# Value pages fetched and multiplied between the steps of the key tiles

## The chip, the cores and the metric

The kernel is one program on the 8 cores of one Trainium2 chip, in two dies of four (cores 0 to 3 and 4 to 7). The metric is the device time in microseconds of the slowest core. Each core has TensorE (PE), VectorE (DVE), ScalarE (ACT) and GpSimd (POOL), and a queue SP that issues DMAs. No data passes between cores.

## The reference, cut to what matters

The step is a two-layer decoder trunk for a prompt of 1024 tokens and 8 samples with 4 new tokens each. Layer 0 is a pooling mixer, layer 1 attention with a forget term. For the sample the attention reads 32 pages of 128 cached keys and values:

```python
def rms_norm(x, g):
    xf = x.astype(F32)
    y = xf * lax.rsqrt(jnp.mean(xf * xf, axis=-1, keepdims=True) + RMS_EPS)

# sample: c_past = lp - reversed cumsum of lp over 4096 rows, per head; c_new = cumsum(logf)
s = jnp.einsum('bqhd,bkhd->bhqk', qb, k) * scale
s = s + jnp.swapaxes(cqb, 1, 2)[..., :, None] - ckT[:, :, None, :]
s = jnp.where((kpos[None, :] <= qpb[:, None])[None, None], s, -jnp.inf)
p = jax.nn.softmax(s, axis=-1)
return jnp.einsum('bhqk,bkhd->bqhd', p.astype(v.dtype), v)
# then y = (o * silu(z)) @ w_out, x = x + y, final rms_norm
```

The softmax of a sample row runs over 4096 cached keys and the new ones.

## The kernel before, in words

Core c owns 128 prompt tokens (block c) and sample c. Every core computes layer 0 and all keys and values of the prompt up to its block (padded to the same length), so all cores do the same work. `CH` is the list of weight chunks in order: kinds u, z, m, o (mixer), v, q, g, k (attention inputs) and w (output). For each chunk SP loads w_raw (512 KB at most), ACT casts it to w_hi (`high`), POOL or DVE forms w_lo = w_raw - w_hi (`low`), and TensorE multiplies three times (high*high, high*low, low*high) through `row_step`, line 730, nine matmuls for each of eight k. A tile's result sits in one of two halves of PSUM and VectorE drains it. A chunk is loaded into its slot when the slot's chunk before it has been multiplied.

Five programs, written out by hand, are the order of the work; semaphores join them.

Start: ACT writes h_hi(k), the squares go to POOL (`square_sum`, line 524), DVE writes h_lo(k) (`norm_low`, line 1113). Behind k = 4 to 7 DVE runs four scans each (`page_sums`, line 1148), running sums of the sample's log forget values. Then come the norm sums on PE (line 778), the pool tiles (`pool_tile`, lines 1163 to 1195) and `page_decay`. The decay rows go to a buffer in HBM.

Units: between value tiles TensorE multiplies queries with key rows of four pages (`unit_scores`, line 842), which POOL's indirect DMAs have fetched (line 553) and DVE has transposed (line 1430); DVE copies the scores to s_sb (line 1435).

Key tiles: eight row tiles of kind k (line 730) make the prompt's keys. Their weights alternate between two slots. After the fourth DVE adds decays, loaded into d_sb, to all sample scores and takes a maximum.

Head loop: rounds f = 0 to 8, two heads of the prompt each. A round has scores (lines 920 to 928), the maximum (DVE, 1493), exp (ACT, 662), the normalised p (DVE, 1500), turns of p on PE (964) and their copies (ACT 667, DVE 1504), values (978) and the gate (1509). The sample's work is in between: scores with the new tokens (987), one maximum over old and new (1478 to 1489), exp (675), turns of the probabilities (`sample_turn`, 1001) with their copies to pt_s (681), and from round 1 on five pages a round (`sample_page`, 1016). POOL fetches the pages (583) into eight buffers from the end of the key tiles on. The new tokens and the sums are added in round 7 (1025, 1029), DVE divides (1519 to 1523) and PE turns o_n (1061).

Output: eight tiles (line 759) with the w chunks, whose casts are in rounds 6 to 8, then the final norm.

## Time and profile before

| | us |
|---|---|
| median of 3 runs (range) | 1093.97 (1093.43 to 1102.17) |
| profiled execution, its time | 1095.73 |
| its span, slowest core (core 1) | 1093.9 |
| fastest core (core 6) | 1061.7 |
| TensorE busy | 1023.8 (94%) |
| VectorE busy | 568.3 (52%) |
| GpSimd busy | 329.9 (30%) |
| ScalarE busy | 204.0 (19%) |

A span runs from a core's first instruction to its last. Matmul ends are modelled and overlap with the next start, so distances are best read from start to start. Times in rows are from the core's own start. "Idle before" names what the engine waited for; "issue" means that the profile shows nothing that it waited for.

### The profile page before, as it was taken

The numbers are of one execution on the slowest core, as the hardware profiler recorded it, in microseconds if no ns is written. First come the engines' busy times: TensorE is split into PE (matmuls) and PEld (weight loads), VectorE is DVE, ScalarE is ACT, GpSimd is POOL, SyncE is SP. The second block draws the span as 40 slices with busy tenths as digits, with TensorE's granted clock in tenths as the row PEclk, the third lists the DMA queues.
The fourth block names the chain that finished last, engine by engine and source line by source line (L and its number), as shares of the span: only waits on it lengthen the run. The fifth ranks groups of instructions, "written<-read, shape, count | busy, mean of one in ns | idle before, by whom it ended". The sixth has DMA issues, their size and how long they took to land.

```text
span 1093.9 us, 16188 instructions; the slowest of 8 cores (1061.7 to 1093.9 us)
## 1 busy us (share of the span) xinstructions
PE 1023.8 (94%) x7258; PEld 973.1 (89%) x7258; DVE 568.3 (52%) x766; ACT 204.0 (19%) x253; POOL 329.9 (30%) x185
## 2 busy tenths in 40 slices
PE   5799999999999999999999998986999999998886
PEld 4799999999999999999999998986999999954456
DVE  5795335582336583336683438367466522044465
ACT  6311101002111002111011117143000001033242
POOL 5521313112213203122112128345444411134333
PEclk9899999999999999999999999698999999989898
DMA  8112111111111112021011112065377611187540
GB/s 252 30 30 50 47 49 58 49 30 58 40 58 58 30 30 67 30 77 40 29 49 49 31 68 68 1 173 152 100 234 229 193 40 59 39 213 233 174 171 21
DMA packets 29151, 93.29 MB, mean 85 GB/s; under 512 B 3413, under 2 KB 5749, under 8 KB 29050
## 3 DMA queue, kind: packets, MB, share of 16 engines
q1 hardware_dynamic: 19322, 58.22, 17.7%
q0 software_dynamic: 9328, 33.84, 10.6%
q8 instruction: 57, 0.93, 0.3%
q10 hardware_dynamic: 432, 0.19, 0.1%
q14 instruction: 12, 0.10, 0.0%
HBM read 90.04 MB, written 2.20 MB: 84 GB/s over the span
## 4 chain that ended last, share of the span: by engine, by line
PE 83%; DVE 9%; issue 1%; ACT 1%; another core or an unknown queue 1%; DVEq 0%
PE ps L730 62%; PE ps L759 3%; PE ps L806 3%; PE ps L807 3%; PE ps L808 3%; DVE hl L1113 2%; PE ps L920 2%; PE ps L842 1%; PE ps L978 1%; PE ps L1016 1%; PE ps L964 1%; PE ps L928 1%; DVE x L1221 1%; DVE pp_nm L1493 1%
## 5 line engine op out<-in xcount | busy, mean ns | idle before, releaser
L517 POOL TENSOR_TENSOR w_lo<-w_raw,w_hi 128x1024 fp32r<-128x1024 f32 (+2 forms) x98 | 222.3, 2277 | 608.2 <-ACT w_hi L592 608.0
L730 PE MATMUL ps<-hl,w_hi 128*128 128x344 f32 (+1 forms) x1920 | 359.7, 323 | 22.0 <-DVE hl L1113 19.5
L730 PEld LDWEIGHTS ps<-hl,w_hi 128*128 128x128 f32 x1920 | 315.0, 190 | 24.8 <-issue 14.8
L730 PE MATMUL ps<-hl,w_lo 128*128 128x344 f32 (+1 forms) x960 | 205.2, 322 | 0.0
L592 ACT CAST w_hi<-w_raw 128x1024 fp32r<-128x1024 f32 (+2 forms) x105 | 101.3, 973 | 477.0 <-DMA w_raw<-in_weights 446.9
L730 PEld LDWEIGHTS ps<-hl,w_lo 128*128 128x128 f32 x960 | 162.5, 190 | 0.0
L1221 DVE TENSOR_TENSOR x<-x,ps 128x1032 f32<-128x1032 f32 x64 | 78.5, 1228 | 69.9 <-PE ps L730 69.5
L806 PE MATMUL ps<-w_hi,hl 128*128 128x256 f32 (+1 forms) x288 | 85.6, 297 | 5.2 <-DVE hl L1113 4.8
L730 PE MATMUL ps<-y_hi,w_hi 128*128 128x344 f32 (+1 forms) x384 | 81.3, 320 | 2.9 <-DVE t L1208 1.6
L807 PE MATMUL ps<-w_lo,hl 128*128 128x256 f32 (+1 forms) x288 | 84.0, 292 | 0.0
L808 PE MATMUL ps<-w_hi,hl 128*128 128x256 f32 (+1 forms) x288 | 83.8, 291 | 0.0
L730 PE MATMUL ps<-y_lo,w_hi 128*128 128x344 f32 (+1 forms) x384 | 81.1, 320 | 0.0
L730 PE MATMUL ps<-y_hi,w_lo 128*128 128x344 f32 (+1 forms) x384 | 81.0, 319 | 0.0
L1202 DVE TENSOR_TENSOR t<-ps,r_bc 128x1032 f32<-128x1032 f32 x16 | 19.7, 1232 | 94.7 <-PE ps L730 94.7
L730 PEld LDWEIGHTS ps<-y_hi,w_hi 128*128 128x128 f32 x384 | 63.7, 188 | 4.0 <-DVE x L1221 2.1
L730 PEld LDWEIGHTS ps<-y_hi,w_lo 128*128 128x128 f32 x384 | 64.1, 188 | 0.0
L730 PEld LDWEIGHTS ps<-y_lo,w_hi 128*128 128x128 f32 x384 | 63.9, 188 | 0.0
L806 PEld LDWEIGHTS ps<-w_hi,hl 128*128 128x128 f32 x288 | 56.7, 197 | 7.7 <-issue 4.8
L633 ACT ACTIVATE t<-t 128x1032 f32<-128x1032 f32 x16 | 17.1, 1067 | 229.8 <-DVE t L1202 229.8
L808 PEld LDWEIGHTS ps<-w_hi,hl 128*128 128x128 f32 x288 | 56.8, 197 | 0.0
L807 PEld LDWEIGHTS ps<-w_lo,hl 128*128 128x128 f32 x288 | 56.8, 197 | 0.0
L1208 DVE SCALAR_TENSOR_TENSOR t<-ps,par,t 128x1032 f32<-128x1032 f32 x16 | 20.7, 1291 | 66.3 <-PE ps L730 66.3
(208 smaller groups left out, 1287.1 us busy)
## 6 DMA issues: line engine op xcount, KB each, us to landing
w_raw<-in_weights SPq DMA_DIRECT2D x86, 512.0 KB, 5.6
x<-in_x_t SPq DMA_DIRECT2D x8, 516.0 KB, 15.1
w_raw<-in_weights SPq DMA_DIRECT2D x16, 256.0 KB
d_sb<-decay SPq DMA_DIRECT2D x2, 512.0 KB, 6.9
w_raw<-in_weights SPq DMA_DIRECT2D x2, 408.0 KB
out_k<-k_all SPq DMA_DIRECT2D x1, 528.0 KB
out_y<-out_g SPq DMA_DIRECT2D x2, 264.0 KB, 2.1
k_raw<-in_cache_k,k_idx POOLq DMA_INDIRECT x32, 7.0
```

Source lines behind the costliest of these rows:

```text
L517: nc.gpsimd.tensor_tensor(w_lo[s][:, 0:width], w_raw[s][:, 0:width], w_hi[s][:, 0:width].bitcast(F32), ALU.subtract).then_inc(pool_wl, 1)
L592: nc.scalar.copy(w_hi[s][:, 0:width], w_raw[s][:, 0:width]).then_inc(act_wh, 1)
L730: mm = nc.tensor.matmul(out, w, a[b], start=first and i == 0, stop=last and i == 2)
L759: mm = nc.tensor.matmul(ps[:, 3 * half, 0:2 * OWN].rearrange("p (h t) -> p h t", h=2), w[:, c], both(k), start=k == 0 and w is w_hi[s], st ...
L806: nc.tensor.matmul(out, high, w_hi[s][:, c], start=k == 0, stop=False)
L807: nc.tensor.matmul(out, high, w_lo[s][:, c], start=False, stop=False)
L808: mm = nc.tensor.matmul(out, low, w_hi[s][:, c], start=False, stop=k == KT - 1)
L920: nc.tensor.matmul(ps[:, score_bank(r) + b, :], q_t[rows, f, 0:P], k_all[rows, f, 512 * b:512 * b + 512], start=True, stop=False, tile_pos ...
L1113: V.scalar_tensor_tensor(h_lo[:, k, :], x[:, k, :], par[:, W_G + KT * n + k:W_G + KT * n + k + 1], h_hi[:, k, :].bitcast(F32), ALU.mult, A ...
L1202: freed(V.tensor_tensor(thirds(t2[:, 0:T]), half_ps(TILE[key][0]), thirds(r_bc[:, :]), ALU.mult), key)
L1208: freed(V.scalar_tensor_tensor(thirds(t1[:, 0:T]), half_ps(TILE[key][0]), par[:, col:col + 1], thirds(t2[:, 0:T]), ALU.mult, ALU.mult), key)
L1221: freed(V.tensor_tensor(row, row, half_ps(TILE[key][0]), ALU.add), key)
```

## The change

1. The scans of the log forget values stand behind the four pool tiles of group 0 (four scans each), and the product with the triangle that uses their totals behind the tile z0.
2. The decay rows are laid out anew and go straight into s_sb, one load of 1 MB that SP issues behind chunk q3; the unit's scores are added to them (two operations a unit) and a maximum for each unit is kept. So the sample's maximum over old keys is there when the units end. Exp follows during the key tiles.
3. `key_tile`: behind every second step of the key tiles 2 to 7 stands a page, 24 in all; three turns stand in tile 2 and one behind tile 1. Their copies go back into s_sb. The other eight pages are in rounds 0 to 3, two each. The pages have eight buffers at new places, five of them free during the key tiles, and POOL fetches them between the low parts of the key chunks.
4. New tokens: their own scores (s_nw), a second maximum joined with the first, and a factor st_a = exp(first maximum's term - joined one's) for the old part, whose product DVE saves in round 3 (o_1); new part and sums in round 4, o_n turned in round 5.
5. w chunks: six have slots that are free when the key tiles end, and are cast in rounds 1 to 6; two wait for the last scores and the last page.

```diff
@@ slots
-    slot += [rest[1], rest[0], a, b] + [SLOTS + 2 + n for n in range(KT - 4)]
+    slot += [rest[1], rest[0]] + [SLOTS + 2 + n for n in range(KT - 4)] + [a, b]
...
+    slot = [p % 5 for p in range(20)] + [0, 1, 4, 0, 1, 4, 5, 6, 7, 0, 1, 5]
...
@@ SP
-                if CH[n] == ("k", 0, 1):
-
-                    wait_done(sp, ("v", 3, "t", 2))
-                    sp.wait_ge(st_dec, 16)
-                    for hh in range(2):
-                        src = decay[8 * hh:8 * hh + 8].rearrange("c g u k -> (c g) (u k)")
-                        sp.dma_start(d_sb[:, hh, :], src.unsqueeze(1).to_broadcast([32, NQ, PAST // 4])).then_inc(ld_d, 16)
+                if CH[n] == ("q", 0, 3):
+
+                    wait_done(sp, X_TILE[KT - 1])
+                    sp.wait_ge(st_dec, 32)
+                    src = decay.rearrange("c g u h k -> (c g) (u h k)")
+                    sp.dma_start(s_sb[:, :, :, :].rearrange("p u h k -> p (u h k)"),
+                                 src.unsqueeze(1).to_broadcast([32, NQ, 2 * QUADS * PAGE])).then_inc(ld_d, 16)
@@ GpSimd
-            for n in range(CH_AT["k", 0, 2], CH_AT["w", 0, 0]):
-                low(n)
-
-
-            wait_done(pool, ("k", 0, KT - 1))
-            for p in range(PAGES):
-                if p >= VR:
-                    pool.wait_ge(pe_pv, p - VR + 1)
...
+            for p in range(5):
+                page_rows(p)
+            low(CH_AT["k", 0, 2])
+            for f in range(PAGES_FROM, KT):
+                if f + 1 < KT:
+                    low(CH_AT["k", 0, f + 1])
+                for p in range(PAGES_A_TILE):
+                    page_rows(5 + PAGES_A_TILE * (f - PAGES_FROM) + p)
+            for p in range(5 + TILE_PAGES, PAGES):
+                page_rows(p)
@@ TensorE
+            def key_tile(key, n, f):
+
+                half = tile_start(key)
+                for k in range(KT):
+                    mm = row_step(half, n, h_hi, h_lo, KT, k)
+                    if k == KT - 1:
+                        mm.then_inc(tile_done[half], 1)
+                    if f == PAGES_FROM and k in (1, 3, 5):
+                        sample_turn((k + 1) // 2)
+                    if f >= PAGES_FROM and k % 2:
+                        sample_page(PAGES_A_TILE * (f - PAGES_FROM) + k // 2)
+                if f == PAGES_FROM - 1:
+                    sample_turn(0)
@@ VectorE
             for k in range(KT):
                 norm_low(0, k)
-                if k >= 4:
-                    if k == 4:
-                        dve.wait_ge(ld_lp, 16)
-                    last = page_sums(4 * (k - 4), 4 * (k - 3))
...
+                    if g == 0:
+                        if i == 0:
+                            dve.wait_ge(ld_lp, 16)
+                        last = page_sums(4 * i, 4 * i + 4)
...
             def unit_out(u):
                 dve.wait_ge(pe_qk, u + 1)
-                V.tensor_copy(s_sb[:, :, PAGE * u:PAGE * u + PAGE], b7[:, 0:2 * PAGE].rearrange("p (h k) -> p h k", k=PAGE))\
-                    .then_inc(dve_s, 1)
+                if u == 0:
+                    dve.wait_ge(ld_d, 16)
+                for hh in range(2):
+                    row = s_sb[:, u, hh, :]
+                    last = V.scalar_tensor_tensor(row, b7[:, PAGE * hh:PAGE * hh + PAGE], cq[:, hh:hh + 1], row, ALU.add, ALU.add)
+                last.then_inc(dve_s, 1)
+                dve.wait_ge(dve_s, u + 1)
+                V.tensor_reduce(st_um[:, :, u], s_sb[:, u, :, :], AX, ALU.max)
...
+            def new_sums():
+
+                dve.wait_ge(act_e, 5)
+                link(V.tensor_tensor(st_la[:, :, 0], st_l[:, 0:2], st_a[:, :], ALU.mult))
+                V.tensor_scalar(st_la[:, :, 1], st_a[:, :], con[:, C_P0:C_P0 + 1], None, ALU.mult)
+                V.tensor_tensor(st_la[:, :, 0], st_la[:, :, 0], st_l[:, 2:4], ALU.add).then_inc(dve_la, 1)
```

VectorE at the start, before (hl is the pair h_hi and h_lo, pfx the running sums):

```order
L1113 SCALAR_TENSOR_TENSOR hl<-x,par,hl 128x1032 x5
L1148 SCALAR_TENSOR_TENSOR pfx<-ones,lp 32x128 x4
L1113 SCALAR_TENSOR_TENSOR hl<-x,par,hl 128x1032
L1148 SCALAR_TENSOR_TENSOR pfx<-ones,lp 32x128 x4
L1113 SCALAR_TENSOR_TENSOR hl<-x,par,hl 128x1032
```

The same place in the changed kernel, and then the end of the first pool tile:

```order
L1190 SCALAR_TENSOR_TENSOR hl<-x,par,hl 128x1032 x8
L1325 CAST ident_b<-con 128x128
...
L1272 TENSOR_TENSOR po_lo<-t_152,po_hi 128x1024
L1272 TENSOR_TENSOR po_lo<-t_152,po_hi 128x8
L1225 SCALAR_TENSOR_TENSOR pfx<-ones,lp 32x128 x4
L1240 COPY u_sb<-st_t 128x15
L1247 TENSOR_TENSOR u_sb<-ps,r_bc 128x1032
```

The eight hl stand together, and four scans stand between the first pool tile and the drain of the second.

TensorE in round 3 of the head loop, before (p_p are a head's probabilities, v_pg a page, s_sb the sample's, q_t and k_all the prompt's queries and keys):

```order
L964 MATMUL ps<-con,p_p_155 128x128 x8
L920 MATMUL ps<-k_all,q_t 128x512 x2
L928 MATMUL ps<-ckq,st_all 128x512 x2
...
L964 MATMUL ps<-con,p_p_156 128x128 x8
L1016 MATMUL ps<-v_pg,pt_s 16x256 x20
L1004 MATMUL ps<-con,s_sb 4x128 x2
L978 MATMUL ps<-p_t_105,v_sb 64x128
```

Round 2 of the changed kernel:

```order
L1066 MATMUL ps<-con,p_p_161 128x128 x8
L1023 MATMUL ps<-k_all,q_t 128x512 x2
L1031 MATMUL ps<-ckq,st_all 128x512 x2
...
L929 MATMUL ps<-v_pg_178,s_sb 16x256 x4
L929 MATMUL ps<-v_pg_171,s_sb 16x256 x4
L1066 MATMUL ps<-con,p_p_162 128x128 x8
L1099 MATMUL ps<-con,s_nw 4x128 x2
L1082 MATMUL ps<-p_t_109,v_sb 64x128
```

Five pages (20 matmuls) behind the second turn have become two, ahead of it; rounds 4 to 8 have none.

## Rows read from the trace of the kernel before

**Rows 1.** Spans of cores and the mean granted clock of TensorE.
```profile
core 1: 1093.9 us, clock 0.969
core 7: 1070.1 us, clock 0.976
```
**Rows 2.** Chain of waits, core 1, merged: start, length, what.
```profile
66.32 129.21 PE ps L730 x810
```
**Rows 3.** Busy time by stretches, core 1: PE, PEld, DVE, ACT, POOL; clock; DMA share, GB/s.
```profile
790.00:866.00 76.00, 75.02 (x955) 72.09 (x954) 47.61 (x65) 4.20 (x4) 38.20 (x34) 1.00 0.78 228
877.00:958.70 81.70, 81.70 (x571) 81.20 (x569) 15.83 (x12) 7.58 (x7) 14.35 (x6) 1.00 0.15 46
983.50:998.30 14.80, 12.06 (x114) 7.06 (x110) 5.78 (x10) 5.05 (x9) 8.37 (x9) 1.00 0.94 275
```
**Rows 4.** Timeline of the start, core 1: start, busy, instruction, count [idle before].
```profile
16.29 22.13 POOL L524 TENSOR_TENSOR sq_sum<-sq_sum,sq 128x1032 f32<-128x1032 f32 x7 [0.95 <-ACT sq L603]
26.67 5.79 DVE L1148 TENSOR_TENSOR_SCAN pfx<-ones,lp 32x128 f32<-32x128 f32 x4
33.70 2.08 PE L730 MATMUL ps<-hl,w_hi 128*128 128x344 f32 x6 [3.80 <-DVE hl L1113]
45.10 1.35 DVE L1148 TENSOR_TENSOR_SCAN pfx<-ones,lp 32x128 f32<-32x128 f32 x4
48.16 1.97 PE L778 MATMUL ps<-ones,sq_sum 128*128 128x1 f32 x18
64.87 1.23 DVE L1170 TENSOR_TENSOR u_sb<-ps,r_bc 128x1032 f32<-128x1032 f32 x1
```
**Rows 5.** Lines 920 and 759, core 1: ns min/median/max, first to last start.
```profile
L920 PEld LDWEIGHTS ps<-k_all,q_t x64: 182/186/334, 958.7 to 1053.1; 64*128 64x128 f32 x64
L759 PE MATMUL ps<-y_own,w_hi x64: 278/284/498, 1067.0 to 1086.2; 128*128 128x264 f32 x64
```
**Rows 6.** The same lines on core 7.
```profile
L920 PEld LDWEIGHTS ps<-k_all,q_t x64: 182/184/186, 958.1 to 1030.6; 64*128 64x128 f32 x64
L759 PE MATMUL ps<-y_own,w_hi x64: 279/284/390, 1046.0 to 1062.4; 128*128 128x264 f32 x64
```
**Rows 7.** Timeline of TensorE, core 7, a round of the head loop.
```profile
1009.40 1.13 PE L920 MATMUL ps<-k_all,q_t 64*128 64x512 f32 x4
...
1013.86 2.35 PE L1016 MATMUL ps<-v_pg,pt_s 128*16 128x256 f32 x40
1016.14 1.97 PE L978 MATMUL ps<-p_t,v_sb 128*64 128x128 f32 x32
...
1019.06 1.13 PE L920 MATMUL ps<-k_all,q_t 64*128 64x512 f32 x4
```
**Rows 8.** Waits of core 1, 958 to 1094 us: total, times, longest.
```profile
DVE s_sb L1478 <- remote: 4.3, 1, 4.3
PE ps L978 <- issue: 4.6, 7, 1.1
PE ps L964 <- issue: 4.3, 8, 0.9
```
**Rows 9.** Timeline of core 1, head loop.
```profile
994.63 0.38 PE L978 MATMUL ps<-p_t,v_sb 128*64 128x128 f32 x3 [0.49 <-issue]
...
999.99 2.08 PE L920 MATMUL ps<-k_all,q_t 64*128 64x512 f32 x4
...
1045.06 1.03 PE L964 MATMUL ps<-con,p_p 128*128 128x128 f32 x8
...
1048.25 0.75 DVE L1500 TENSOR_SCALAR p_p<-p_p,pp_r 128x1024 f32<-128x1024 f32 x1
```
**Rows 10.** DMA issues: size each, us from issue to landing.
```profile
w_raw<-in_weights SPq DMA_DIRECT2D x86, 512.0 KB, 5.6
d_sb<-decay SPq DMA_DIRECT2D x2, 512.0 KB, 6.9
```
**Rows 11.** Timeline of TensorE, core 4, a page behind a wait.
```profile
977.32 0.62 PE L1016 MATMUL ps<-v_pg,pt_s 128*16 128x256 f32 x8 [1.08 <-DMA v_pg<-in_cache_v,v_idx]
```
**Rows 12.** Waits of TensorE, core 7, 950 to 1063 us.
```profile
PE ps L1061 <- DVE o_n L1523: 1.8, 1, 1.8
PE ps L978 <- ACT p_t L667: 1.4, 1, 1.4
```

More of the change, by code:

```diff
@@ L158, with page_slots @@
 SLOT, TURN, BEFORE, FREE_SLOT = weight_slots()
+def page_slots():
+    slot = [p % 5 for p in range(20)] + [0, 1, 4, 0, 1, 4, 5, 6, 7, 0, 1, 5]
+    seen, turn, before = {}, [], []
+    for p, at in enumerate(slot):
+        earlier = seen.setdefault(at, [])
+        turn.append(len(earlier))
+        before.append(earlier[-1] if earlier else None)
+        earlier.append(p)
+    return slot, turn, before
+PAGE_SLOT, PAGE_TURN, PAGE_BEFORE = page_slots()
+LOW_PAGES = 1 + max(p for p in range(PAGES) if PAGE_SLOT[p] in (2, 3))
+TILE_PAGES = (KT - PAGES_FROM) * PAGES_A_TILE
 def chunk_width(c):
@@ L281, in build @@
         pt_n = place("pt_n", [NQ, NH, NQ], F32, in_h(16480))
[L282 removed]
+        assert 14400 >= 12288 + 2 * KT * OWN and 16480 + NH * NQ <= HL + P
         sq_o = place("sq_o", [P, KT, OWN], F32, in_h(8192))
@@ L343, in build @@
         p_t.append(place("p_t1", [P, TT, P], F32, in_y(5 * N_OWN + 1024)))
+        v_pg = [place(f"v_pg{i}", [P, DM], F32, where) for i, where in enumerate(
+            [at_hi + 4096 * FREE_SLOT, at_hi + 4096 * (FREE_SLOT + 1), at_lo + 4096 * FREE_SLOT, at_lo + 4096 * (FREE_SLOT + 1),
+             in_y(5 * N_OWN + 1024), in_h(8192), in_h(14400), in_h(15424)])]
         at_vn = max(at[0], in_y(5 * N_OWN + 2048))
@@ L368, in build @@
         k_full = [sem(f"k_full{e}") for e in range(4)]
-        v_full = [sem(f"v_full{i}") for i in range(VR)]
+        v_full = [sem(f"v_full{i}") for i in range(len(v_pg))]
         st_dec, st_pool, st_lf, st_k, st_v, st_y = (
@@ L643, in scalar_program @@
             high(N_MIX + 4)
-            for n in range(N_MIX + 5, CH_AT["w", 0, 0]):
+            for n in range(N_MIX + 5, CH_AT["k", 0, 3]):
                 high(n)
```

294 lines of the change are left out of this document (166 added, 128 removed).

## The prediction, made before the run

> **What bounds the kernel now.** I read the spans of the cores first: core 1 is the slowest at 1093.9 us, core 7 needs 1070.1 us with the same program [rows 1]. The profiled execution took 1095.7 us (span 1093.9 and 1.8 around it); the median of the runs is 1094.0 us, so what I take off the span I take off the median. The chain of waits shows one piece of TensorE matmuls from 66.3 us on [rows 2], and the table by stretches shows TensorE busy for all of 877 to 958.7 us (the key tiles), but for only 12.1 of 14.8 us in a stretch of the head loop behind it [rows 3]. So a microsecond counts wherever TensorE waits: before 66 us, and in the head loop.
>
> Two stretches matter. **The start:** the first tiles need hl for each of eight k, and VectorE does four scans behind each of the last four: 5.79 us for the first group and nearly as much for the second, which is a row like it. TensorE waits 3.80 us for the hl behind them, and twice more, 1.4 and 1.6 us [rows 4]. **The head loop:** on core 1 it lasts from 958.7 (first L920) to 1067.0 (first L759), 108.3 us [rows 5]; on core 7 from 958.1 to 1046.0, 87.9 us [rows 6]. Both start it at the same time, so the 20 us by which the cores differ come from here. On core 7 a round takes 9.66 us (1009.40 to 1019.06), of which 2.28 are five value pages (1013.86 to 1016.14, where the next work starts), and TensorE never waits for a page [rows 7]. On core 1 TensorE stands 4.6 and 4.3 us at "issue", in pieces near the end of rounds 2 to 5, and VectorE 4.3 us at "remote" [rows 8]; behind such a spell scores run at half clock (2.08 us instead of 1.13) [rows 7, 9]. Rounds 6 and 7, with few pages left to fetch, have no such gap, and core 7 has none. All cores of the first die have them at the same place of the program, about one round apart. I read them as waits for instructions that come late while pages are being fetched at 94% of the DMA engines [rows 3].
>
> **The change, part by part, for core 1.**
>
> Start. The scans go behind the pool tiles. VectorE then has eight hl in a row. It is held by GpSimd (seven sums in 22.13 us, 3.16 each [rows 4]), so I pace the three hl that are left after 26.7 us at 3.15 each: the last ends at 36.1 instead of 45.1. TensorE works 2.9 us on each of them, so its norm sums start at 39.1 instead of 48.16: 9.0 earlier. The next limit is the second pool tile's drain (64.87): it comes behind the first pool tile and now also behind four scans, 1.35 us when GpSimd leaves them alone (as the last group), 5.8 when it holds them [rows 4]. So 9.0 - 1.4 = 7.6; held, 3.2. Later pool tiles take VectorE 6.7 us and a tile of TensorE 11.4, which hides 1.35 and mostly 5.8; if not, the first mix tile waits. **-7.5 us** (-9 to -3).
>
> Decay rows. One 1 MB load moves from an empty stretch of the DMA engines at 864 us (two loads there, 6.9 us to landing [rows 10]) into SP's queue behind the fourth query chunk at 714 us, ahead of the fifth. That stretch is 80% full and delivers a chunk each 2.1 us, so later chunks come 2 to 4 us later. VectorE's forget ratio stops TensorE there for 3.9 us anyhow (a wait by DVE q_t ending at 735.1), which covers most. **+1** (0 to 4).
>
> Unit stage. The eight copies of scores become two additions and a maximum, some 0.5 us each more; VectorE is busy 47.6 of 76 us there, TensorE 75.0 [rows 3]. **0**; without the cover, 4.
>
> Key tiles. 24 pages at 2.28/5 = 0.457 us make 11.0, four turns, each eight transposes as in a head's turn, at 1.03 make 4.1 [rows 7, 9]. Nothing in this stretch is free for them, TensorE is full. A page by itself between full-array matmuls is not shown. From below it is the 0.457 of a page among pages, since its columns have to pass; from above the 0.62 us of a page that stood alone behind a wait [rows 11], 14.9 for 24. It is nearer to the first, as TensorE does not run empty here: I take 11.8, **+15.9** (15 to 19). The loads: POOL issues them, each tile's four behind the low part of the next key chunk; with five buffers a page is asked for some 9 to 13 us into a tile and needed 6 us or more into the next. Key chunks have two slots: issued at a tile's start, 5.6 us to landing [rows 10], 1.0 cast, 2.4 low part, some 9.3 of now 13.3 us. That leaves 4 us for the pages' traffic. Page 23, whose buffer is shared with page 20, is tightest: issued 3.3 us into the last tile, needed at 12.5, against 7 us that key rows took.
>
> Head loop. From core 7's 87.9: off go 24 pages (11.0) and the turns (4.1). Off too the waits at the end, 1.8 for o_n and 1.4 behind it [rows 12], since the sample's sums now end three rounds earlier. But rounds then run into their own chain: scores end and a turn starts at 1045.06, the next head's p is normalised at 1049.00 [rows 9], 3.9 later, while without pages TensorE has only 1.0 + 1.9 of turn and values. So four rounds without pages wait 1.0 each: +4.2. VectorE gets about 5 us more small work for sums and the joined maximum, most in gaps: +1. That gives 87.9 - 15.1 - 3.2 + 4.2 + 1 = 74.8. Core 1 comes from 108.3. The loop's first 15 us still fetch six output chunks, three pages and the outputs, so I leave 3 us of late instructions: 77.8, **-30.5**.
>
> Output stage. It lasts 19.2 us on core 1 and 16.4 on core 7 [rows 5, 6]; core 1 lost 2 us at a drain that VectorE did late beside GpSimd's four low parts, and then clock. Six of eight low parts now come in the head loop: **-2.5** (0 to -3).
>
> Late instructions in the key tiles: key rows were fetched at 228 GB/s beside TensorE with 1.0 us lost in 76 [rows 3]; new traffic is 12.6 MB in 95 us, 130 GB/s. **+1.5** (0 to 8).
>
> Sum: -7.5 + 1 + 15.9 - 30.5 - 2.5 + 1.5 = -22.1, 1072 us. For core 7: -7.5 + 1 + 15.9 - 13.1 = -3.7, 1066: the dies come together, and that is where the gain is.
>
> The Trainium skill (Runtime: NRT & Kernel Launch, Instruction fetch mechanics) has the sequencer fetch the next 256 instructions by its own DMA queue while it runs the present ones, and calls the cost mostly hidden. By that sentence late fetches would not make 9 us of gaps, and they would have another cause that the pages need not take with them: it stands behind rival A.
>
> **Rivals.**
>
> A. The gaps at "issue" belong to the first die or to the dense instructions of a round, and stay, or go with the pages to the key tiles. For: core 7 fetches as much and has none. Against: rounds 6 and 7 have none on core 1. Price: 8.9 of gaps and about 5 of clock, less what I left in: 1072 + 12 = 1084.
>
> B. Pages or key chunks come late in the key tiles. All four cores of a die now fetch beside weights that have two slots. If a chunk takes 4 us more than the cover, six tiles wait 2 to 4 us: +12 to +24, 1084 to 1096. Against: the unit stage moved more and TensorE stayed at 75 of 76.
>
> C. **Slower than before:** the rounds of the head loop are now thinner, with about 1 us of waiting in 8.5, and TensorE's clock goes to 1.2 GHz in them. The rows show it at half after a spell of 2.7 us of idle in 4 (2.08 us instead of 1.13 [rows 7, 9]), and full after single gaps of 1 us. At half clock the 7.4 us of work in a round become 12.9, 4.5 us more than the 8.4, in seven rounds +31: 1103 to 1104. It decides once rounds idle as in the disturbed ones; four such rounds would give 1090. The Trainium skill (TensorE: Matmul & The Clock Gate, A second HAM failure mode) describes micro-idles between groups of matmuls that make the clock oscillate; by it the result would be this rival's.
>
> D. The scans give nothing at the start, since POOL's sums or the pool tiles behind them are the limit: 1072 + 5 to 7 = 1078.
>
> **Numbers.** Forecast 60% (1063 to 1080 with its bounds), A 17%, B 9%, C 5%, D 9%. About 1% (11 us) is what a measurement of this kernel can tell from no change. Faster by over 1% is under 1083: the forecast, D, and a part of A: 78%. Slower by over 1% is above 1105: C in full and the worst of B: 5%. The rest, 17%, is the same. Predicted 1073, range 1062 to 1088.
>
> **What would show it.** In the profile after: norm sums at about 39 us, the long piece of TensorE from about 59 us instead of 66.3. Key tiles from 879 (less 7) to the first scores 95 us long instead of 80, TensorE without waits for value pages. First scores to first output matmul 75 to 78 us on every core, no "issue" gaps on cores 0 to 3 and the two dies within 6 us of each other. Wrong if "issue" rows stay (A), if TensorE waits for value pages or the low weights in key tiles (B), or if the granted clock of the head loop is below 0.9 on the second die (C).

## The result, and the profile after

The changed kernel took 1083.69 us (median of 20 runs) against 1094.39 us for the kernel before (20 runs beside them): a ratio of 0.991, with a 95% interval of 0.989 to 0.993. That is 10.7 us faster, 0.9%. The forecast was 1073 us, 21 us faster: the sign was right, the size was twice what came. The ratio and its interval leave out the executions (up to 1155 us) in which one die showed a lower granted clock.

The profiled execution took 1083.24 us. The spans of the cores say where the loss of before has gone. Core, span, mean granted clock; the last two rows are the medians of the two dies:

```profile
core 1: 1081.4 us, clock 0.980
core 7: 1074.4 us, clock 0.981
die 0 (median of its cores): 1079.9 us, clock 0.981
die 1 (median of its cores): 1073.3 us, clock 0.983
```

Core 1 was 23.8 us behind core 7 [rows 1]; now it is 7.0 behind, and the medians of the dies are 6.6 apart. The line of the first score products and that of the output products, on core 1 and on core 7 (ns min/median/max; first to last start), answer to [rows 5, 6]:

```profile
L1023 PE MATMUL ps<-k_all,q_t x64: 589/641/694, 978.8 to 1048.0; 64*128 64x512 f32 x64
L823 PE MATMUL ps<-y_own,w_hi x64: 281/284/391, 1058.2 to 1073.7; 128*128 128x264 f32 x64
...
L1023 PE MATMUL ps<-k_all,q_t x64: 589/641/694, 971.8 to 1041.0; 64*128 64x512 f32 x64
L823 PE MATMUL ps<-y_own,w_hi x64: 279/284/391, 1051.2 to 1066.7; 128*128 128x264 f32 x64
```

The head loop takes 79.4 us on core 1 (1058.2 less 978.8) and 79.4 on core 7, and 79.3 or 79.4 on all others; it was 108.3 and 87.9. So in the loop the dies did come together, and no core has a spell in it in which TensorE waits at "issue". From here on such a stretch of short waits, for which the profile shows no cause, is called a spell. But it is not as short as forecast (74.8 for core 7). Cutting the span of core 1 at the same events in both traces gives the whole account:

| stretch, core 1 | before | after | difference | forecast |
|---|---|---|---|---|
| up to the end of the second norm sums | 696.2 | 691.9 | -4.3 | -7.5 |
| from there to the first unit's products | 102.2 | 104.8 | +2.6 | +1 |
| units | 80.4 | 83.0 | +2.6 | 0 |
| key tiles (to the first scores) | 79.9 | 99.1 | +19.2 | +17.4 |
| head loop | 108.3 | 79.4 | -28.9 | -30.5 |
| behind it | 26.9 | 23.2 | -3.7 | -2.5 |
| span | 1093.9 | 1081.4 | -12.5 | -22.1 |

Five of the six terms came out worse. Each is taken by itself below.

**The start.** TensorE on core 1 (start, busy, instruction, count, idle before it), and behind it VectorE:

```profile
39.83 1.97 PE L842 MATMUL ps<-ones,sq_sum 128*128 128x1 f32 x18
42.81 1.18 PE L794 MATMUL ps<-hl,w_hi 128*128 128x344 f32 x6 [1.01 <-DVE w_lo L1318]
...
60.27 1.19 PE L794 MATMUL ps<-hl,w_hi 128*128 128x344 f32 x6 [3.62 <-DVE u_sb L1248]
...
85.13 0.23 PE L979 MATMUL ps<-tot,con 32*32 32x16 f32 x2 [1.90 <-DVE tot L1348]
...
83.51 1.36 DVE L1225 TENSOR_TENSOR_SCAN pfx<-ones,lp 32x128 f32<-32x128 f32 x4
84.91 0.17 DVE L1348 COPY tot<-pfx 32x16 f32<-32x16 f32 x1
```

The norm sums come 8.3 us earlier (39.83 for 48.16 [rows 4]; forecast 9.0). Then it is given back in three places: 1.0 at a low part of VectorE; 1.4 at the second pool tile's drain (a wait of 3.62, which was 2.2); and 1.9 at the small product of the page totals, which TensorE now does behind the first gate tile and which waits for the last scan (1.9 on cores 1, 3 and 5; 0.4 or nothing on the others). What reached the long rows is read from the chain of waits, at the same addition in both kernels, of before and then of after (start, length, what):

```profile
513.56 1.23 DVE x L1221
```
```profile
509.20 1.23 DVE x L1298
```

That is 4.4 us. It is 4.3 at the second norm sums on core 1, and 3.7 as a mean of the eight cores (692.0 us for 695.7).

**The decay rows.** ScalarE stands still for the fifth query chunk, which is behind the 1 MB load (issued at 709.6 us, 8.9 us to landing) in the queue:

```profile
719.93 1.05 ACT L638 CAST w_hi<-w_raw 128x1024 fp32r<-128x1024 f32 x1 [4.65 <-DMA w_raw<-in_weights]
```

**The units.** The spells have not left the program. One of 2.1 to 2.9 us of waits is now here, on cores 0 to 3, where the kernel before had 0.5 to 1.2 us. The chain of core 0, and the same products on core 5:

```profile
857.65 1.99 PE ps L906 x54
859.64 0.31 issue
...
860.71 0.44 PE ps L906 x5
861.15 1.00 issue
862.15 1.12 PE ps L794 x6
863.27 0.34 issue
```
```profile
854.91 1.89 PE ps L906 x64
856.79 11.54 PE ps L794 x72
```

Units take 83.0 us on the first die (mean of four cores, 80.0 before) and 79.5 on the second (79.3 before). GpSimd's first page fetch starts at 861.7 us on core 1, whose spell starts at 863.5.

**The key tiles.** One page behind two row steps, core 1:

```profile
907.31 1.21 PE L794 MATMUL ps<-hl,w_hi 128*128 128x344 f32 x6
...
909.78 0.63 PE L794 MATMUL ps<-hl,w_lo 128*128 128x344 f32 x3
910.35 0.62 PE L929 MATMUL ps<-v_pg,s_sb 128*16 128x256 f32 x8
910.90 1.21 PE L794 MATMUL ps<-hl,w_hi 128*128 128x344 f32 x6
```

Two steps and a page take 3.59 us (910.90 less 907.31), two steps alone took 79.7/28 = 2.85. So a page costs 0.73 us here, not 0.49; 24 of them 17 to 18. The four turns are four transposes each (not eight, as I had them): 0.36 to 0.43 each instead of 1.03. In us, the pages came out at 17.5 instead of 11.8, the turns at 1.6 instead of 4.1, and the 1.5 for spells in this stretch at 0. The errors partly cancel: +19.2 for the stretch instead of +17.4. TensorE waits for no page, key chunk or low part; the table by stretches (busy time of PE, PEld, DVE, ACT, POOL; clock; DMA share, GB/s) has it full in the key tiles, and at full clock in the head loop too:

```profile
891.90:978.90 87.00, 87.00 (x638) 71.79 (x636) 9.74 (x8) 7.51 (x9) 31.91 (x27) 1.00 0.50 159
978.90:1058.20 79.30, 71.07 (x595) 41.97 (x592) 54.06 (x104) 36.07 (x68) 19.52 (x12) 1.00 0.37 106
```

**The head loop.** TensorE in a round with two pages, and VectorE beside it, core 1:

```profile
1012.22 1.06 PE L929 MATMUL ps<-v_pg,s_sb 128*16 128x256 f32 x16
1013.20 1.09 PE L1066 MATMUL ps<-con,p_p 128*128 128x128 f32 x8
1014.62 1.97 PE L1082 MATMUL ps<-p_t,v_sb 128*64 128x128 f32 x32 [0.33 <-ACT p_t L713]
1017.27 1.09 PE L1066 MATMUL ps<-con,p_p 128*128 128x128 f32 x8 [0.68 <-DVE p_p L1593]
...
1011.96 1.22 DVE L1586 TENSOR_REDUCE pp_nm<-ps 128x1 f32<-128x1024 f32 x1 [2.35 <-PE ps L1031]
1014.33 0.69 DVE L1597 COPY p_t<-ps 128x512 f32<-128x512 f32 x1 [1.15 <-PE ps L1066]
1014.94 1.21 DVE L1586 TENSOR_REDUCE pp_nm<-ps 128x1 f32<-128x1024 f32 x1
```

From turn to turn such rounds take 10.02 and 9.64 us; a round without pages takes 8.53 (1036.22 to 1044.75). The forecast let a round without pages run at 8.4, which was near. It did not see that the pages now stand ahead of the second head's turn, with VectorE's copy of that turn between its two maxima: VectorE waits 1.15 us for it, and each page is in the round's chain. One more round is long, the one with the sample's sums: 10.42 us (1025.80 to 1036.22), 1.9 more than 8.53. VectorE copies a head's turn behind the sums there, and TensorE waits 1.18 us for it.

The forecast also took more off the loop than was in it. On core 7 the turns of before are two groups of eight transposes, 1.0 us each, so 2.1 us and not 4.1:

```profile
972.48 1.11 PE L1001 MATMUL ps<-con,s_sb 128*128 128x128 f32 x8 [0.33 <-ACT p_t L667]
...
985.82 1.09 PE L1001 MATMUL ps<-con,s_sb 128*128 128x128 f32 x8
```

### The profile page after: what moved, and what is told of

Same layout as the page of the kernel before. It is cut to its first block, busy times and chain, and to the rows that moved or that the text cites. A ratio compares the mean times of both kernels' runs of the same rounds, so it can differ in the third digit from the quotient of the medians.

```text
span 1081.4 us, 16222 instructions; the slowest of 8 cores (1071.8 to 1081.4 us)
## 1 busy us (share of the span) xinstructions
PE 1019.6 (94%) x7258; PEld 964.0 (89%) x7258; DVE 566.2 (52%) x794; ACT 204.4 (19%) x258; POOL 331.6 (31%) x185
## 3 DMA queue, kind: packets, MB, share of 16 engines
q1 hardware_dynamic: 19194, 58.22, 17.4%
## 4 chain that ended last, share of the span: by engine, by line
PE 81%; DVE 12%; issue 1%; DMA 1%; ACT 1%; DVEq 0%
PE ps L794 61%; PE ps L870 3%; PE ps L871 3%; PE ps L872 3%; PE ps L823 3%; PE ps L1023 2%; DVE hl L1190 2%; PE ps L929 2%; PE ps L906 2%; DVE pp_nm L1586 1%; PE ps L1066 1%; PE ps L1031 1%; DVE x L1298 1%; DMA w_raw<-in_weights 1%; DVE t L1260 1%
## 5 line engine op out<-in xcount | busy, mean ns | idle before, releaser
L870 PE MATMUL ps<-w_hi,hl 128*128 128x256 f32 (+1 forms) x288 | 85.6, 297 | 5.0 <-DVE hl L1190 4.6
L679 ACT ACTIVATE t<-t 128x1032 f32<-128x1032 f32 x16 | 17.1, 1068 | 240.4 <-DVE t L1279 240.4
```

Of the source, the lines that this page charges most:

```text
L870: nc.tensor.matmul(out, high, w_hi[s][:, c], start=k == 0, stop=False)
```

## The experiments

All are timed beside the kernel before on the same chip; each ratio is to that. Stage lengths are read from each one's profile at the events of the table above. The runs were made on several chips. **Which die has the spells went with the chip, not with the kernel:** the kernel before, timed beside each run, had cores 0 to 3 behind beside runs 1 to 4, 11 and 14 (two chips), and cores 4 to 7 beside runs 5 to 10, 12 and 13 (a third; beside run 5, 1079 to 1092 us on cores 4 to 7 and 1068 to 1074 on cores 0 to 3). Where a run had spells, they were on the same die as in the kernel before on its chip. I call it the slower die. Since chips differ, a difference of medians between two runs is less sure than a stage length that is the same on all eight cores.

**1. The start alone**, put on the kernel before.

```diff
-                if k >= 4:
-                    ...
-                    last = page_sums(4 * (k - 4), 4 * (k - 3))
+                    if g == 0:
+                        ...
+                        last = page_sums(4 * i, 4 * i + 4)
+                    if c == ("z", 0, 0):
+                        pe.wait_ge(dve_tot, 1)
```

> The kernel before, with the start of the change alone: the decay scans behind the pool tiles and the small product of the page totals behind the first gate tile. Theory S (the start gave 4.4 us and no more): the row copies of the norm come 7.3 us earlier, the second drain of the pool tiles gives back 1.4 and the product of the totals, which waits for the last scan, 1.9, so that the long rows from 200 us on stand 4.4 us earlier than before on every core, and the run is 0.4% faster, about 1089.5 us (1088 to 1091). Rival P (the prediction's term): 7.5 us earlier, 1086.5 us. Rival N: what the start gains is taken up by the weights' loads further on, and nothing is left: 1093 to 1094 us.

Measured: 1091.3 us, ratio 0.997 (0.994 to 0.999). The second norm sums end at 692.4 us, mean of eight cores, for 695.7 before: 3.3 us. That is nearest to theory S, which had 4.4; the prediction's 7.5 is outside. Key tiles (79.9) and the loop of the slower die (96 to 110) are as before, so the start does nothing else.

**2. The decay load later.**

```diff
-                if CH[n] == ("q", 0, 3):
+                if CH[n] == ("v", 1, 0):
```

> The changed kernel with the 1 MB load of decay rows issued behind the first value chunk of the second group (about 749 us) instead of behind the fourth query chunk (709.6 us). Theory L: the load stood in the queue just where the query chunks were late (4.65 us of ScalarE waiting for a chunk at 719.9 us), which costs 2.5 us between the end of the norm rows and the first unit; without it the first scores of the keys come 2 to 2.5 us earlier against the norm rows, and the kernel takes 1081.3 us (1081 to 1082). Rival F: the loss there comes from the forget rows' small work on VectorE, and the time stays at 1083.7 us. If the load itself is late at its new place, unit 0 waits for it and it is slower, 1086 us.

Measured: 1081.6 us, ratio 0.990 (0.987 to 0.992). The time is what theory L gave, but its interval holds the changed kernel's 0.991 as well, and the stretch varies from core to core by more than what is looked for (97 to 107 us). Over all profiles, its mean over cores is 101.4 us in six kernels with the load behind the fourth query chunk (this change and runs 3, 4, 6, 7, 8) and 101.2 in the four with it moved (runs 2, 12, 13, 14): no difference. The core with the longest stretch has 103.7 to 107.4 (mean 105.4) in the first six and 102.7 to 103.7 (mean 103.3) in the four. It has 101.9 to 103.4 (mean 102.9) in the six kernels with the two loads of before. So the load seems to make the unluckiest core about 2 us slower; as these profiles show it, not as a timed difference, and that core is not in each run the slowest one (not in run 3).

**3. Pages behind the second turn.**

```diff
+                if f:
+                    prompt_turn(2 * f - 1)
                 for p in pages_beside(f):
                     sample_page(p)
-                if f:
-                    prompt_turn(2 * f - 1)
```

> The changed kernel with the pages of a head round multiplied behind the turn of its second head instead of ahead of it. Theory C (the chain of a round is what counts): a round without pages takes 8.53 us, the rounds with two pages 10.02 and 9.66, as two pages (0.99 us) stand ahead of the turn, and VectorE copies that turn between its two maxima. Behind the turn TensorE has about 1 us to spare, so the rounds with pages come down to 8.6 to 8.9: head loop 76.5 to 77.5 us instead of 79.3, time 1081.5 us (1081 to 1082.5). Rival W (TensorE's own work sets the round): nothing changes, 1083.7 us.

Measured: 1079.8 us, ratio 0.987 (0.984 to 0.990), head loop 76.0 us on every core (79.3). The chain of a round, core 1:

```profile
999.84 0.99 PE ps L929 x16
1000.83 0.31 PE ps L1099 x2
1001.14 1.90 PE ps L1082 x32
...
1003.17 1.07 PE ps L1066 x8
...
1011.68 1.09 PE ps L1066 x8
```

From 1003.17 to 1011.68 a round is 8.51 us. Theory C, with 3.3 us where 2 to 3 were expected; the loop is the same on all eight cores, and the medians (1079.8 and 1083.7) are from two chips.

**4. Pages in fours.**

```diff
+                    elif f >= PAGES_FROM and k == KT - 1:
+                        for p in range(PAGES_A_TILE):
+                            sample_page(PAGES_A_TILE * (f - PAGES_FROM) + p)
...
+            + [at_k + 4 * T * f for f in (7, 6, 5, 4)])]
```

> The changed kernel with the four pages of each of the key tiles 2 to 6 multiplied together at the tile's end, not one behind every second k; the last tile keeps one at a time. Three more buffers and one more lie in rows of the keys that are written later. Theory G (each change between full rows and narrow pages costs): a page behind two row steps costs 0.72 us (a pair of steps takes 3.57 instead of 2.85), a page among pages 0.46, so a change costs about 0.27, and 15 of 24 go: the key tiles take 95.3 us instead of 99.2, time 1079.7 us (1079 to 1081). Rival M (a page costs 0.72 us by its own, from the loads of its narrow weights or the traffic): nothing changes, 1083.7 us. If pages come late at their group, TensorE waits there for a page and it is slower than that.

Measured: 1078.0 us, ratio 0.986 (0.984 to 0.988), key tiles 94.7 us on every core (99.1). Four pages together:

```profile
901.71 1.92 PE L930 MATMUL ps<-v_pg,s_sb 128*16 128x256 f32 x32
903.56 1.22 PE L795 MATMUL ps<-hl,w_hi 128*128 128x344 f32 x6
```

15 changes between full rows and narrow pages less save 4.5 us, 0.30 each. Theory G; run 13, with four single pages less, has 2.8 us less again (91.9), 0.70 a page. This term of the forecast was wrong: a page among pages costs 0.457, as taken from a round of before, and what comes on top is the change into it and back. The Trainium skill (TensorEngine Tiling (Array Packing), Key Properties) says that changing the tiling mode drains TensorE. By that rule, singles would cost more than fours, and the trace agrees; what the change costs here is the 0.30 us.

**5. A sixteenth of the bytes**, on the kernel before.

```diff
+                cut, rows = (HD, cache_v[0].rearrange("n k h d -> (n k h) d")) if p >= VR else (DM, v_rows)
```

> The kernel before, with the value pages from the ninth on fetched as rows of 64 numbers instead of 1024 (the same number of transfers and of rows in each, 1/16 of the bytes; what the sample's pages give is then not its result). Everything else stays, the products too. Theory T (late instructions on the first die come from the bytes in flight): the spells of issue of 4.6 and 4.3 us and the half clock behind them are gone, and the head loop takes 88 us on cores 0 to 3 (102 to 108 before), as on cores 4 to 7; time 1074 to 1077 us. Rival D (they come from the number of GpSimd's transfers or rows): cores 0 to 3 stay at 102 to 110 us, time 1092 to 1094. Rival I (the dense instructions of a round alone, on the first die): the same 102 to 110.

Measured: 1094.6 us, ratio 1.000 (0.998 to 1.002). Head loop 99.7 to 113.8 us on the slower die, 87.7 to 88.2 on the other: nothing changed. Nor did the waits at "issue", 5.3 to 8.7 us in the loop on the slower die (5.3 to 8.8 in the kernel before). Theory T, which was the reading of the prediction ("while pages are being fetched at 94% of the DMA engines"), falls. The number of fetches and of the rows in them was kept; this run does not separate the two.

**6. First pages fetched behind the units.**

```diff
                 elif at < 4:
                     wait_done(pool, ("v", 3, "t", 2))
+                    pool.wait_ge(pe_qk, QUADS)
```

> The changed kernel, with the first four pages fetched only when the last unit's scores are done, about 880 us, not from 861.7 us on, as in the changed kernel. There cores 0 to 3 lose some 3 us at issue around 860 to 867 us, in the last units' products, and cores 4 to 7 nothing (units 83 us long on the first die, 79 to 80 on the second). Theory T (bytes in flight beside dense instructions): the loss goes, the units take 80 us on cores 0 to 3, and the time is 1081.5 us (1080.5 to 1083). Rival U (the units' own denser work on VectorE or their place in the program): 83 us stay, 1083.7. If the pages are late now (12.4 us to landing), the third key tile waits up to 2 us for page 0.

Measured: 1080.8 us, ratio 0.988 (0.983 to 0.992). Units 79.6 us on the slower die; in run 8, on the same chip with the old place, 82.7 there. What is left is one wait of 0.4 to 0.8 us. Key tiles 99.2: nothing is late. Theory U falls: the spell goes when GpSimd's first fetches do not stand beside the units, and it is not the units' own new work. That it is their bytes, as theory T has it, this run can't tell, and run 5 speaks against it.

**7. 12 MB of plain transfers beside the head loop.**

```diff
+            for i in range(24):
+                pool.dma_start(extra[i], v_rows[128 * i:128 * i + 128, :]).then_inc(st_x, 16)
```

> The changed kernel with 24 transfers of 512 KB added, from the cache of values to a scratch tensor in device memory, issued by GpSimd behind the last page, from about 995 us on; no engine uses what they bring. Theory T: the spells of issue come back in the head loop of cores 0 to 3 (head loop 90 to 105 us instead of 79.3) and not on cores 4 to 7 (79 to 82). Rival P (what makes instructions late are the pages' scattered rows or the pages' products, not bytes): all cores stay at 79 to 81 us. In both the output chunks may come late by a few us in the output stage.

Measured: 1109.6 us, ratio 1.014 (1.009 to 1.018). Head loop 87.1 to 87.5 us on cores 0 to 3 and 86.1 to 87.4 on cores 4 to 7: longer by 8, but alike on both dies, without the spells. So DMA engines that are full through the loop (share 1.01 on core 0) do not by themselves make spells. That bytes beside dense products make none, this run can't tell: its rounds have at most two pages, and run 5 is the one with the dense products. Neither theory had the 8 us. They come from one piece, which all eight cores have. On core 1:

```profile
992.94 5.86 DVE L1611 TENSOR_TENSOR y_own<-z_t,y_own 128x128 fp32r<-128x128 f32 x1
```

This subtraction takes 0.28 us elsewhere. It begins while GpSimd issues the last of the 24 transfers (981.47 to 993.98) and ends with the second of two low parts in a row (994.00, 4.64 us). TensorE waits 6.04 us for what comes behind it, and the scores that follow take 2.08 us instead of 1.13. Run 13 shows the same hold. The rest of the loss is the output chunks, which come late behind this traffic.

**8. Scans and page totals later.**

```diff
-                        last = page_sums(4 * i, 4 * i + 4)
+                        last = page_sums(4 * i - 4, 4 * i + 4 * (i // 3))
-                    if c == ("z", 0, 0):
+                    if c == ("m", 0, 0):
```

> The changed kernel with no scans behind the first pool tile, four behind the second, four behind the third and eight behind the fourth, and the product of the page totals behind the first mix tile instead of ahead of it. Theory S: the drain of the second pool tile comes 1.4 us earlier (TensorE waits 2.2 instead of 3.6 us there) and the wait of 1.9 us for the totals is gone, so the long rows stand 3.3 us earlier, 7.7 against the kernel before; time 1080.5 us (1080 to 1081.5). Rival Q: VectorE's decay rows, now later, hold the mixed rows' copies and TensorE waits for them at the first output tile: half of it or less, 1082 to 1084 us.

Measured: 1082.3 us, ratio 0.990 (0.986 to 0.993). TensorE's waits on core 5, start to 690 us (total, times, longest):

```profile
PE ps L794 <- DVE u_sb L1248: 2.4, 1, 2.4
...
PE ps L794 <- DVE w_lo L1318: 1.0, 1, 1.0
```

3.6 has become 2.4 and the wait for the totals is gone. The second norm sums end at 689.5 us, mean of eight cores, 2.5 less than after; 3.3 were expected. In the time 1.4 us is seen, less than this measurement can tell. What is left of the difference is open: on core 5 a value tile of this stretch ran its products at 0.23 us instead of 0.13, at a lower granted clock (0.90 from 600 to 700 us, 0.98 on core 3). In the changed kernel it is the other way round (0.98 on core 5, 0.90 on core 3), so this is not the edit's doing.

**9, 10, 11. What the spells need.** On the kernel before, from the ninth page on: a quarter of the products; no fetch; both.

```diff
-                for j in range(4):
+                for j in range(1 if p >= VR else 4):
```
```diff
-            for p in range(PAGES):
+            for p in range(VR):
```

> The kernel before; of the pages from the ninth on only one of the four products of each page is left (what the sample's pages give is then not its result); all are fetched as before. So TensorE issues 20 instead of 80 instructions for a round's five pages, while transfers stay. Theory I (late instructions come where TensorE's instructions are dense, on one die): the spells go and the head loop of the slower die falls from 102 to 114 us to 80 to 84, level with the other die. Rival D (they come from GpSimd's transfers beside the loop): the spells stay, the slower die's head loop is 10 us or more longer than the other's.

> The kernel before with no value page fetched from the ninth on: the products run on what the eight buffers hold (the sample's pages are then not its result). All of TensorE's instructions stay, 24 of GpSimd's transfers and their bytes are gone. Theory I: the spells stay, the head loop of the slower die is 100 to 112 us, the other's 87 to 88. Rival D: both dies at 87 to 88 us.

> The kernel before with both cuts: from the ninth page on nothing is fetched and one of four products is left (the sample's pages are then not its result). Theory B (it takes both, dense instructions of TensorE and GpSimd's many transfers beside them; either alone makes 2 to 6 us): the head loop of both dies is level within 1 us, 84 to 87 us. Rival X (one die has late instructions by itself): that die stays 2 to 5 us longer, 87 to 91 us.

| kernel | time, us | head loop, slower die | other die |
|---|---|---|---|
| before, chip of the first profile | 1094.4 | 102.1 to 108.3 | 87.8 to 90.2 |
| run 5: 1/16 of the bytes | 1094.6 | 99.7 to 113.8 | 87.7 to 88.2 |
| run 9: 1/4 of the products | 1080.3 | 90.9 to 94.0 | 85.6 to 87.8 |
| run 10: no fetch | 1079.8 | 87.5 to 91.4 | 85.6 to 88.1 |
| run 11: neither | 1077.3 | 86.9 to 90.7 | 87.2 to 89.4 |

Ratios: 0.988 (0.984 to 0.992) for run 9, 0.988 (0.983 to 0.992) for run 10; run 11 is one execution. With both, the slower die is 15 us or more behind; with one of the two, 5.4 (run 9) and 2.3 us (run 10); with neither, 0.8 (means 89.3 and 88.5). The waits at "issue" say it more sharply. In the loop on the slower die they add up to 5.3 to 8.8 us in the kernel before and to 0.4 to 1.4 in run 9 (on core 4 this row is all of it); runs 10 and 11 have none on any core:

```profile
PE ps L964 <- issue: 1.4, 3, 0.7
```

So without GpSimd's fetches there are no spells, with or without the products; with the fetches, a quarter of the products leaves a small part of them. Theory B, that it takes both, holds for the spells: GpSimd's fetches **and** TensorE's dense instructions beside them. That either alone makes 2 to 6 us is not shown. What differs from core to core in runs 10 and 11 goes with the granted clock. The loop by stretch on core 1 and on core 2 of run 11:

```profile
956.90:1047.30 90.40, 85.42 (x656) 50.63 (x655) 52.86 (x95) 38.38 (x70) 17.04 (x12) 0.96 0.34 100
```
```profile
955.40:1042.30 86.90, 82.41 (x657) 48.23 (x656) 53.26 (x95) 39.22 (x71) 17.53 (x13) 1.00 0.36 104
```

The level of run 11, 87 to 91, was to be 84 to 87: a miss, of which this shows the clock; why these cores got a lower one is open.

**Are the spells instructions that are fetched late?** The trace of the kernel before speaks against it. It lists the transfers of instructions as a kind of their own. The queue q8 has 57 of them, 16 KB each, which fits TensorE (14516 matmuls and loads in the profile). In the head loop there are six on core 1 and six on core 7, and they take the same: 1.02 and 1.01 us as a mean. Of the 15 waits at "issue" on core 1, 11 have no such transfer beside them. From 1009.0 to 1024.5 us, where two spells start (the first, from 1009.9 to 1013.7, lies in it as a whole), only GpSimd's queue moves anything:

```profile
q0 software_dynamic: 958, 3.51, 65.2%
```

In run 7 these transfers take longer, 1.2 to 1.8 us as a mean of a core, and its head loop has no spell. So what holds TensorE back in a spell stays open. The runs show what takes the spells away, not how they arise.

**12 to 14. All edits together, and two other shares of the pages.** The first has edits 2, 3, 4, 6 and 8. The second puts 20 pages into key tiles 2 to 6 and 12, three each, into rounds 2 to 5. The third spreads GpSimd's low parts.

```diff
+PAGES_FROM, PAGES_A_TILE, PAGES_A_HEAD, HEADS_FROM = 2, 4, 3, 2
```
```diff
                     page_rows(p)
                     p += 1
+                    if p in (25, 28, 31):
+                        low(CH_AT["w", 0, (p - 25) // 3])
```

> The changed kernel with all five edits that were run alone: the decay load behind the first value chunk of the second group, the pages of a round behind its second turn, pages in fours at the end of key tiles 2 to 6, the first pages fetched behind the last unit, and the scans 0/4/4/8 with the product of the totals behind the first mix tile. By the stages of the single runs: load -1 to -2.5 us, turn -3.3, fours -4.5, first pages -3 on the slower die, scans -2 to -3: together -14.8, so 1069 us (1067 to 1071). Rival: the edits shade one another, since each was worth something to the slowest core only, and 1073 us or more stay.

> As the kernel with all five edits, but 20 pages in key tiles 2 to 6 (in fours, none in the last tile) and 12 in rounds 2 to 5 of the head loop, three behind each second turn, none in rounds 0 and 1. Theory C (rounds from the second on are set by their chain, which leaves TensorE 1 to 1.5 us): four single pages less in the last tile -3.0 us, rounds 0 and 1 without pages -1.9, rounds 2 to 5 +0.3 each: 1065.5 us (1064 to 1068). Rival I: with 3 pages a round is dense in instructions again, they come late on one die as in the kernel before, and it takes 1072 us or more, with that die 8 us behind the other.

> As the kernel with 20 pages in key tiles and 12 in rounds 2 to 5, but GpSimd makes the low parts of the first output chunks between the fetches (behind the 25th, the 28th and the 31st page) and not in one piece behind the last. Theory H (VectorE's small subtraction, 9.4 us long instead of 0.2, was held by four low parts in a row of 9.2 us): no single VectorE piece is over 2.4 us, the head loop falls from 87.3 us to 76 to 77 on every core, key tiles stay at 92 us, and the time is 1068.5 us (1067 to 1070). Rival R (three pages a round are too many, and TensorE or late pages make the 87 us): head loop 83 to 88 us, 1077 to 1081 us. Rival I: cores of one die 5 us or more behind the others in the head loop.

| kernel | time, us | ratio (95%) | key tiles | head loop |
|---|---|---|---|---|
| 12: all five | 1071.2 | 0.979 (0.976 to 0.983) | 94.7 | 75.9 to 76.0 |
| 13: 20 and 12 pages | 1081.5 | 0.989 (0.985 to 0.994) | 91.9 | 86.9 to 88.0 |
| 14: and low parts spread | 1067.8 | 0.976 (0.971 to 0.980) | 91.9 | 76.1 to 76.2 |

Run 12 is 12.5 us below the changed kernel, of 14.8 expected. Run 13 missed by 16 us, and not by the rival that I had named: both dies are alike, and TensorE waits for no page. GpSimd's and VectorE's timeline, core 0:

```profile
1002.54 0.94 POOL L621 DMA_INDIRECT v_pg<-in_cache_v,v_idx  x1 [5.39 <-PE ps L932]
1003.50 9.24 POOL L549 TENSOR_TENSOR w_lo<-w_raw,w_hi 128x1024 fp32r<-128x1024 f32 x4
```
```profile
1003.46 9.44 DVE L1612 TENSOR_TENSOR y_own<-z_t,y_own 128x128 fp32r<-128x128 f32 x1
```

A subtraction that takes 0.28 us elsewhere took 9.44: as long as four subtractions of GpSimd in a row (9.24), which had piled up behind the last page's fetch. Spread (run 14), the same line is short again, and the loop is 11 us shorter with the same pages (core 3; line, form, count, busy, mean ns, idle before):

```profile
L1614 DVE TENSOR_TENSOR y_own<-z_t,y_own 128x128 fp32r<-128x128 f32 x8 | 2.3, 284 | 0.4 <-ACT y_own L722 0.4
...
L1622 DVE TENSOR_SCALAR hm_l<-con,st_r 128x4 f32<-128x4 f32 x1 | 2.1, 2119 | 0.0
```

Theory H is shown: order alone, in one queue, was worth 11 us of the loop on every core (13.8 between the medians, which are from two chips). The second of these rows is the same thing once more, in the changed kernel too: a product of 128x4 numbers that takes 2.11 us (at 1027.21) while GpSimd's low part runs (1026.94, 2.35 us). The Trainium skill (SBUF — State Buffer, Who interferes with whom) says that VectorE and GpSimd share one pair of ports, which the one that issues first holds for its whole instruction while the other is blocked; of VectorE's instructions, it says, those with two inputs in SBUF need it against GpSimd's reads, and some with one input do. By that rule the small one is not slow but waiting, and the trace agrees. What runs 7 and 13 add is that a subtraction waited for two and for four instructions in a row and not for one.

Run 14 is the fastest kernel here: 1067.8 us, 2.4% below the kernel before by the ratio. Three pages a round brought no spell back in the loop on either die.

## Why the prediction was wrong

The step that failed is the sizing of the terms in the sum; what the change does was right. Forecast was -22.1 us for core 1, -12.5 came. The largest single miss is the page's price, "nearer to the first", 11.8 us for 24 pages, where the trace has 17.5. The start gave 4.3 instead of 7.5, the units cost 2.6 instead of 0, and core 7's loop took 79.4 instead of 74.8. Part by part:

- **What bounds the kernel:** right. The 20 us between cores were in the head loop, and moving pages out of it took them away on every core.
- **Its reason, "late while pages are being fetched at 94% of the DMA engines":** half right. Fetches are part of it, their bytes are not (run 5), and dense products are the other part (runs 9 to 11). What the engine waits for in a spell is not known. That the gain came all the same is in part luck: moving the pages took both parts out of the loop, whichever it was.
- **Start, -7.5:** -4.4 (run 1: 3.3 as a mean of cores). The step "the next limit is the second pool tile's drain" held with its 1.4, but it stopped there. The page totals' product, which the change puts behind the first gate tile, waits for the last scan: 1.9 on core 1. A low part took 1.0 more. Its bounds, 9 to 3, hold what came.
- **Decay rows, +1:** +2.6 in this stretch on core 1, +1.1 as a mean of the cores, within 0 to 4. The stretch differs by 6 us and more between cores in either kernel, so this says little; the ten profiles give about 2 on the unluckiest core and nothing as a mean.
- **Unit stage, 0:** +2.6 on core 1. The cost sits not in VectorE's added work, which was covered, but in the first four fetches, which the change puts beside the units' dense products (run 6). The prediction counted late instructions for the key tiles only (+1.5); no spell is there.
- **Key tiles, +15.9:** +19.2. "It is nearer to the first": the page's price was taken between 0.457 and 0.62 and was 0.73, outside both. I had bounds for a page after a wait and a page among pages, but none for a page between full rows (run 4). The turns, four transposes and not eight, went the other way: 1.6 for 4.1.
- **Head loop, -30.5:** -28.9 on core 1, from two errors. On core 7: 79.4 instead of 74.8. 2.0 of the forecast was never there, as the turns of before were 2.1 us and not 4.1. The order of the round costs 3.3 (pages ahead of a turn, run 3) and the round of the sums 1.9. Together these are more than the 4.6 that are missing; how they share it is not shown. On core 1, the 3 us left for late instructions were not needed. That the term came within 2 us is luck.
- **Output stage, -2.5:** -3.7 on core 1, outside its bounds (0 to -3). All cores have 23.2 to 23.5 us now, for 24.1 to 27.8 before.
- **Rivals.** A (1084, though its own terms, 8.9 and 5 less 3, make 1083) has the measured time, and not the mechanism: no spell stayed in the loop or went to the key tiles; one of 2 to 3 us came up at the units. B and C did not happen: no wait for a page, clock 1.00 in the loop although TensorE is idle for 8 of its 79 us. D's time did not come, but its half came true: the pool tiles and what stands behind them limit the start. Behind A stood a sentence of the Trainium skill (Runtime: NRT & Kernel Launch, Instruction fetch mechanics), by which fetching instructions is mostly hidden. The trace agrees with it: the transfers of instructions take 1.0 us on either die, and most waits of a spell have none beside them. As A had it, the spells have another cause; but they did go with the pages.

The direction survived since the one large term, 29 us, was read from a difference between cores and not from a sum of prices. The size did not, since the smaller terms were each read to their first limit and no further, and one count (the transposes of a turn) was wrong in two of them.

## What to carry to other kernels

Price a narrow product at the place where it will stand: between full-array rows it costs its own time (0.457 us here) plus a change there and back (0.30), and a group pays for the change once. Inside a loop that is set by a chain, put filler work behind the step that the next engine waits for, not ahead of it: the same work in another place was worth 3.3 us. Count the instructions of a piece before its price is moved from one stage to another. And when GpSimd and VectorE both subtract, look at what piles up in GpSimd's queue behind a wait: a row of its instructions held one small VectorE instruction for 9.44 us.

## What the runs showed of the hardware

- On one die of a chip, and which one differs from chip to chip, TensorE has spells of short waits for which the profile shows no cause. They need two things at once, GpSimd's indirect fetches and dense TensorE instructions: 5.3 to 8.8 us of waits in the head loop with both, 0.4 to 1.4 with a quarter of the page products, none without the fetches. The bytes of the fetches do not count: 1/16 of them changed nothing (ratio 1.000), while leaving out the fetches took 1.2% off.
- The transfers that bring instructions take as long on the die with spells as on the other (1.02 and 1.01 us as a mean), which speaks against a slow fetch of instructions as the cause.
- Four GpSimd subtractions in a row, 9.24 us, held one VectorE subtraction of 0.28 us for 9.44; two, 4.64 us, held it for 5.86. It did not get in between them.
- A change between full rows and narrow tiles costs TensorE 0.30 us there and back, with the clock at full.
